# Output projection in three split passes, and token chunks of 352, 352 and 384 columns

## What was changed

The convolution stage and both branches cut the 1088 tokens into three chunks of 352, 352 and 384 columns in three PSUM banks instead of four. ScalarE's copy and sigmoid and VectorE's product, which read these banks, become two instructions each (704 and 384 columns). The output projection is split like the others: w_mix_out once at the start of the stage, slice by slice, and the merged tokens tile by tile, two tiles ahead. The transposed h2 now overwrites mT, the one-hot ring and scratch move into other buffers, and w_sh_down is loaded after the last projection, since the split tokens lie in its room.

```diff
@@ constants and buffers
+WIDE = 352
+THIRDS = ((0, WIDE), (WIDE, 2 * WIDE), (2 * WIDE, TOK))
...
+            self.mix_split = self.alias("mix_split", [P, 2, 2, KT, P], F32R)
...
-            self.hot = self.alias("hot", [P, 16, P + NCOL], F32R)
@@ conv_branch
-            ph = [ps(f"cv_ph{i}", [P, 4, 512]) for i in range(2)]
+            ph = [ps(f"cv_ph{i}", [P, 3, 512]) for i in range(2)]
...
-                return ((0, p[:, 0:3, 0:CH], 0, 3 * CH), (3 * CH, p[:, 3, 0:SEQ - 3 * CH], 3 * CH, SEQ),
-                        (SEQ + 2, p[:, 3, SEQ - 3 * CH:CH], SEQ, TOK))
+                at = 2 * WIDE
+                return ((0, p[:, 0:2, 0:WIDE], 0, at), (at, p[:, 2, 0:SEQ - at], at, SEQ),
+                        (SEQ + 2, p[:, 2, SEQ - at:TOK - at], SEQ, TOK))
...
-                                        for c in range(NCH):
-                                            last = pe.matmul(ph[jj % 2][:, c, 0:CH], wp[jj % 3][pw][:, k, :], h[px][:, k, c * CH:(c + 1) * CH],
+                                        for c, (a, b) in enumerate(THIRDS):
+                                            last = pe.matmul(ph[jj % 2][:, c, 0:b - a], wp[jj % 3][pw][:, k, :], h[px][:, k, a:b],
...
-                                act.copy(cb[s][:, :].rearrange("p (c n) -> p c n", n=CH), ph[(3 * s) % 2][:, :, 0:CH]).then_inc(c_read, 1)
+                                act.copy(cb[s][:, 0:2 * WIDE].rearrange("p (c n) -> p c n", n=WIDE), ph[(3 * s) % 2][:, 0:2, 0:WIDE])
+                                act.copy(cb[s][:, 2 * WIDE:TOK], ph[(3 * s) % 2][:, 2, 0:TOK - 2 * WIDE]).then_inc(c_read, 1)
@@ branch
-                                    for c in range(NCH):
-                                        last = pe.matmul(ph[o][:, c, 0:CH], wp[o][pw][:, k, :], v[px][:, k, c * CH:(c + 1) * CH],
+                                    for c, (a, b) in enumerate(THIRDS):
+                                        last = pe.matmul(ph[o][:, c, 0:b - a], wp[o][pw][:, k, :], v[px][:, k, a:b],
...
-                        act.activation(t[:, :, :], ph[0][:, :, 0:CH], ACT.Sigmoid).then_inc(sig, 1)
+                        for to, of in parts(t, 0):
+                            last_part = act.activation(to, of, ACT.Sigmoid)
+                        last_part.then_inc(sig, 1)
...
+                        out = dst if first else t
+                        for (to, _), (gate, of) in zip(parts(out, 1), parts(t, 1)):
+                            last_part = dve.tensor_tensor(to, gate, of, ALU.mult)
@@ mix_and_route
+        h2T = mT
...
+        one_hots = self.cT_lo[:, :, :].rearrange("p k n -> p (k n)")[:, 0:RING * (P + NCOL)].rearrange("p (i n) -> p i n", i=RING)
+        hp, hc = one_hots[:, :, 0:P], one_hots[:, :, P:P + NCOL]
...
+        m_split = [self.mix_split[:, i] for i in range(2)]
+        PASSES = ((0, 0), (0, 1), (1, 0))
...
+            w_split = (self.cT_lo[:, :, 0:D], self.h_hi[:, :, 0:D])
...
@@ mix_and_route, the queue (SyncE)
-                            for dst, n in ((wg, "w_sh_gate"), (wu, "w_sh_up"), (wdn, "w_sh_down")):
+                            for dst, n in ((wg, "w_sh_gate"), (wu, "w_sh_up")):
...
+                    sp.wait_ge(mixed, NT)
+                    sp.dma_start(wdn[:, :, :], I["w_sh_down"][0].rearrange("(k p) n -> p k n", p=P)).then_inc(sh_down_loaded, 16)
@@ mix_and_route, TensorE
+                        pe.wait_ge(m_lo, t + 1)
                         for k in range(KT):
-                            for h in range(2):
-                                last = pe.matmul(pm[t % 2][:R, h, :], mT[:, k, t * P:t * P + R], w[:, k, h * 512:(h + 1) * 512],
-                                                 start=(k == 0), stop=(k == KT - 1))
+                            if t == 0:
+                                pe.wait_ge(w_lo, k + 1)
+                            for px, pw in PASSES:
+                                for h in range(2):
+                                    last = pe.matmul(pm[t % 2][:R, h, :], m_split[px][:, t % 2, k, 0:R], w_split[pw][:, k, h * 512:(h + 1) * 512],
+                                                     start=(k == 0 and (px, pw) == PASSES[0]),
+                                                     stop=(k == KT - 1 and (px, pw) == PASSES[-1]))
@@ mix_and_route, ScalarE
+                    def split_m(t):
...
+                        act.copy(m_split[0][:, t % 2, :, 0:R], mT[:, :, t * P:t * P + R]).then_inc(m_hi, 1)
...
+                    split_m(0)
+                    act.wait_ge(w_loaded, 16)
+                    for k in range(KT):
+                        act.copy(w_split[0][:, k, :], w[:, k, :]).then_inc(w_hi, 1)
+                    split_m(1)
...
                         act.activation(r[:R, t:t + 1], m[:R, t:t + 1], ACT.Sqrt).then_inc(rt, 1)
+                        if t + 2 < NT:
+                            split_m(t + 2)
@@ mix_and_route, VectorE
+                    def split_m(t):
...
+                        dve.wait_ge(m_hi, t + 1)
+                        dve.tensor_tensor(m_split[1][:, t % 2, :, 0:R], mT[:, :, t * P:t * P + R], m_split[0][:, t % 2, :, 0:R].bitcast(F32),
+                                          ALU.subtract).then_inc(m_lo, 1)
...
+                    split_m(0)
+                    for k in range(KT):
+                        dve.wait_ge(w_hi, k + 1)
+                        dve.tensor_tensor(w_split[1][:, k, :], w[:, k, :], w_split[0][:, k, :].bitcast(F32), ALU.subtract).then_inc(w_lo, 1)
+                    split_m(1)
                     dve.wait_ge(bc_loaded, 96)
                     for t in range(NT):
                         norm(t)
+                        if t + 2 < NT:
+                            split_m(t + 2)
```

More of the change, by code:

```diff
@@ L913, in pieces @@
                 p = ph[half]
-                return ((0, p[:, 0:3, 0:CH], 0, 3 * CH), (3 * CH, p[:, 3, 0:SEQ - 3 * CH], 3 * CH, SEQ),
-                        (SEQ + 2, p[:, 3, SEQ - 3 * CH:CH], SEQ, TOK))
+                at = 2 * WIDE
+                return ((0, p[:, 0:2, 0:WIDE], 0, at), (at, p[:, 2, 0:SEQ - at], at, SEQ),
+                        (SEQ + 2, p[:, 2, SEQ - at:TOK - at], SEQ, TOK))
             def cut(ap, n):
-                return ap.rearrange("p (c n) -> p c n", n=CH) if n == 3 * CH else ap
+                return ap.rearrange("p (c n) -> p c n", n=WIDE) if n == 2 * WIDE else ap
             with nc.Block() as block:
@@ L1093, in branch, with parts @@
             wp = [[sb(f"mg_{name}_{o}_{n}", [P, KT, P], F32R) for n in ("hi", "lo")] for o in ("gate", "out")]
-            t = sb(f"mg_{name}_t", [P, NCH, CH])
-            ph = [ps(f"mg_{name}_ph{i}", [P, 4, 512]) for i in range(2)]
+            t = sb(f"mg_{name}_t", [P, TOK])
+            ph = [ps(f"mg_{name}_ph{i}", [P, 3, 512]) for i in range(2)]
+            def parts(v, o):
+                at = 2 * WIDE
+                return ((v[:, 0:at].rearrange("p (c n) -> p c n", n=WIDE), ph[o][:, 0:2, 0:WIDE]),
+                        (v[:, at:TOK], ph[o][:, 2, 0:TOK - at]))
             with nc.Block() as block:
@@ L1182, in step @@
                         dve.wait_ge(sig, i + 2)
-                        dst = mT[:, bass.ds(i, 1), :].rearrange("p k (c n) -> p (k c) n", n=CH)
+                        dst = mT[:, bass.ds(i, 1), :].rearrange("p k n -> p (k n)")
+                        out = dst if first else t
+                        for (to, _), (gate, of) in zip(parts(out, 1), parts(t, 1)):
+                            last_part = dve.tensor_tensor(to, gate, of, ALU.mult)
                         if first:
-                            dve.tensor_tensor(dst, t[:, :, :], ph[1][:, :, 0:CH], ALU.mult).then_inc(y, 1)
+                            last_part.then_inc(y, 1)
                         else:
-                            dve.tensor_tensor(t[:, :, :], t[:, :, :], ph[1][:, :, 0:CH], ALU.mult).then_inc(summed, 1)
+                            last_part.then_inc(summed, 1)
                             dve.wait_ge(summed, i + 1)
-                            dve.tensor_tensor(dst, dst, t[:, :, :], ALU.add).then_inc(y, 1)
+                            dve.tensor_tensor(dst, dst, t[:, :], ALU.add).then_inc(y, 1)
                         if not last:
@@ L1219, in mix_and_route @@
         self.first_w = [self.kept_sem(f"ex_w{i}") for i in range(3)]
+        sh_down_loaded = S("sh_w_down")
         sh_loaded, sh_prod, sh_sig, sh_gated, sh_done = map(S, ("sh_w", "sh_prod", "sh_sig", "sh_gated", "sh_done"))
-        con, mT, h2T = self.con, self.mT, self.h2T
+        con, mT = self.con, self.mT
+        h2T = mT
         place_x = self.place_x
-        hp, hc = self.hot[:, :, 0:P], self.hot[:, :, P:P + NCOL]
         RING = 16
+        one_hots = self.cT_lo[:, :, :].rearrange("p k n -> p (k n)")[:, 0:RING * (P + NCOL)].rearrange("p (i n) -> p i n", i=RING)
+        hp, hc = one_hots[:, :, 0:P], one_hots[:, :, P:P + NCOL]
+        m_hi, m_lo, w_hi, w_lo = map(S, ("mx_m_hi", "mx_m_lo", "mx_w_hi", "mx_w_lo"))
```

(19 more changed lines are left out.)

## The computation

```python
gate_b, gate_c, x_conv, q, k, v, g_conv, g_attn = jnp.split(h @ w_in, offsets, axis=-1)
u = gate_c * x_conv
y_conv = (gate_b * causal_conv(u_ext, w_conv)) @ w_conv_out
y_attn = o @ w_attn_o
merged = jax.nn.sigmoid(g_conv) * y_conv + jax.nn.sigmoid(g_attn) * y_attn
mix = merged @ w_mix_out
x = x + g1 * mix
h = rms_norm(x) * (1 + sc2) + sh2
top_idx, top_w = route(h, w_router, router_bias)
ffn = swiglu(h, w_sh_gate, w_sh_up, w_sh_down) + routed_experts(h, top_idx, top_w, ...)
```

## Baseline

| what | value |
|---|---|
| time, median of 3 runs | 2313.77 us (2312.01 to 2320.36) |
| the profiled execution, its own time | 2313.41 us |
| its span in the trace | 2311.6 us |
| busy share of the span: TensorE, VectorE, ScalarE | 96%, 52%, 42% |
| DMA, mean over the span | 167 GB/s |
| granted TensorE clock, mean | 0.979 |
| convolution matmuls, 272 columns each, 2304 records | 353.1 us busy |
| output projection matmuls, 288 records | 128.2 us busy |
| first and last start of the output projection's matmuls | 1046.2 and 1189.3 us |

### Profiler output for the unedited kernel

One profiled execution on the slowest core, in us unless ns is written; L12 is line 12 of the kernel. 1 busy time (PEld: TensorE's weight loads), 2 busy tenths in 40 slices (PEclk: granted clock), 3 DMA queues, 4 the chain that ended last, 5 costly groups with the idle time before them and its releaser, 6 DMA issues. The chain is left out here.

```text
span 2311.6 us, 43990 instructions
## 1 busy us (share of the span) xinstructions
PE 2209.9 (96%) x12958; PEld 1840.0 (80%) x12959; DVE 1211.6 (52%) x2094; ACT 977.2 (42%) x1746; POOL 474.5 (21%) x532
## 2 busy tenths in 40 slices
PE   5999999999999989999999799999999999999988
PEld 2767669999999989994557688888878888878763
DVE  4633673111332331213557665667777777777866
ACT  3312883121111121111220465667766676666752
POOL 1300000000000000000000234354544444444540
PEclk8999899999999999999999899999999999999999
DMA  7350201112111101125211587889989999988976
GB/s 286 145 211 10 91 1 46 45 45 64 46 45 38 35 19 45 45 79 217 103 53 74 202 255 238 278 261 294 294 268 302 299 314 292 296 292 293 322 234 211
DMA packets 147262, 386.57 MB, mean 167 GB/s; under 512 B 21420, under 2 KB 85748, under 8 KB 122628
## 3 DMA queue, kind: packets, MB, share of 16 engines
q1 hardware_dynamic: 117220, 307.02, 36.4%
q0 software_dynamic: 29808, 78.05, 14.5%
q10 hardware_dynamic: 176, 0.75, 0.1%
HBM read 349.34 MB, written 70.07 MB: 181 GB/s over the span
## 5 line engine op out<-in xcount | busy, mean ns | idle before, releaser
L2055 DVE TENSOR_TENSOR ex_wgu_lo<-ex_stage_gu,ex_wgu_hi (+1 forms) x256 | 296.7, 1221 | 52.4 <-ACT ex_wgu_hi L1981 52.2
L1904 PE MATMUL ex_pgu<-ex_wgu_hi,ex_xT_hi 128*128 (+1 forms) x784 | 315.4, 402 | 8.8 <-DVE ex_xT_lo L2067 8.6
L1837 POOL COPY ex_index_gather<-place_x 128x1 int32 (+1 forms) x101 | 103.9, 1028 | 1049.9 <-issue 1049.9
L1904 PE MATMUL ex_pgu<-ex_wgu_hi,ex_xT_lo 128*128 (+1 forms) x784 | 308.5, 394 | 0.0
L1904 PE MATMUL ex_pgu<-ex_wgu_lo,ex_xT_hi 128*128 (+1 forms) x784 | 308.0, 393 | 0.0
L1981 ACT CAST ex_wgu_hi<-ex_stage_gu (+1 forms) x256 | 249.5, 1047 | 51.8 <-DMA ex_stage_gu<-in_w_exp_up 26.7
L1826 POOL DMA_INDIRECT sum_rows<-ex_y,ex_index_scatter x98 | 173.5, 1771 | 396.5 <-issue 315.1
L966 PE MATMUL cv_ph<-fourth_r,cv_split 128*128 128x272 f32 x1536 | 225.1, 289 | 2.1 <-DVE cv_split L1011 2.1
L966 PEld LDWEIGHTS cv_ph<-fourth_r,cv_split 128*128 128x128 f32 x1536 | 205.5, 189 | 2.2 <-DVE cv_split L1011 2.2
L1904 PEld LDWEIGHTS ex_pgu<-ex_wgu_hi,ex_xT_hi 128*128 128x128 f32 x784 | 148.8, 190 | 40.4 <-issue 10.3
L1904 PEld LDWEIGHTS ex_pgu<-ex_wgu_hi,ex_xT_lo 128*128 128x128 f32 x784 | 148.0, 189 | 31.6
(11 more groups left out here) (326 smaller groups left out, 4044.3 us busy)
## 6 DMA issues: line engine op xcount, KB each, us to landing
ex_stage_gu<-in_w_exp_gate SPq DMA_DIRECT2D x64, 1024.0 KB, 7.4
ex_stage_gu<-in_w_exp_up SPq DMA_DIRECT2D x64, 1024.0 KB, 10.5
ex_stage_dn<-in_w_exp_down SPq DMA_DIRECT2D x64, 1024.0 KB
front_room<-in_w_ada SPq DMA_DIRECT2D x26, 512.0 KB, 6.0
w_ahead<-in_w_in SPq DMA_DIRECT2D x24, 512.0 KB, 3.8
third<-in_w_ada SPq DMA_DIRECT2D x16, 512.0 KB, 8.7
early_late<-in_w_in SPq DMA_DIRECT2D x16, 512.0 KB, 3.8
front_room<-in_w_in SPq DMA_DIRECT2D x3, 2048.0 KB, 12.3
```

The lines of the kernel that those rows point to most:

```text
L1904: last = pe.matmul(pgu[:, :], xT[a][:, k, :], w, start=(k == 0 and (a, c) == PASSES[0]), stop=(k == KT - 1 and (a, c) == PASSES[-1]))
L2055: dve.tensor_tensor(gu_piece(1, slot, q), gu_raw(slot, q), gu_piece(0, slot, q).bitcast(F32), ALU.subtract).then_inc(gu_lo, 1)
```

## Forecast, written ahead of the run

TensorE was taken to set the pace before the experts. Chunks 10 us plus projection 24 less 4 at its start gave 30 us, and 2 more for partly hidden loads: 2282 us, 2273 to 2294 in 8 of 10 cases.

## On the chip

Faster: a run takes 1.3% less time than it did.

The changed kernel takes 2285.35 us (median of 4 runs, 2283.0 to 2286.66) against 2314.66 us (2312.01 to 2320.36) of the kernel before: the ratio is 0.9865, 95% interval 0.9836 to 0.9894. That is 29.3 us, where 32 were forecast. The profiled execution of the changed kernel has a span of 2284.9 us and took 2286.66 us by itself.

A forecast was written before the change was run, and what follows sets the result against it.

The forecast's parts named there:

- Chunks, predicted at 10 us: Convolution and both branches: three matmuls take 493 ns instead of 500 per slice and pass, 10 us less in all.
- 2 more for partly hidden loads: Convolution and branches: longer chunks may hide weight loads in the 272-column fixed part, up to 20 us; 2 us counted.
- Projection, predicted at 24 us over the tiles, less 4 at the start: Output projection: a tile takes 13.8 instead of 16.4 us, 24 us over nine; the start adds about 4 us.
- costs about 4 us, given once: Output projection start: rounding of the first tile, its rest and the first weight slice add about 4 us.
- VectorE hardly binds: Output projection: VectorE's new subtraction brings it to 13.3 us per tile, just under TensorE's 13.8.
- The rival, TensorE at half its clock through the whole projection: Output projection: longer start and VectorE's pace double its 99 us, ending about 2380 us; slower by over 0.5% got 0.02.
- The experts, predicted at no change: Experts' stage: it and the late w_sh_down load do not change the forecast sum.

## Review

### Why the prediction was right

The forecast was 2282 us (2273 to 2294), 32 us faster; measured were 2285.35 against 2314.66 us, 29.3 us faster.

**The main cause.** About two thirds of the gain in the traces is the output projection: a plain float32 matmul of 512 columns occupied TensorE for about 855 ns, and the three split passes that replace it take 3 x 227 = 681 ns. The timeline of the kernel before shows the two records of each such matmul, here of the last tile, by their weight loads: six distances in 2.57 us, 428 ns each.

```profile
1186.27 0.14 PEld L1374 LDWEIGHTS mx_pm<-fourth,mT 128*64 128x64 f32 x1 [0.29 <-issue]
...
1188.84 0.14 PEld L1374 LDWEIGHTS mx_pm<-fourth,mT 128*64 128x64 f32 x1 [0.29 <-issue]
```

In the traces the time from the last addition of the convolution branch to the last tile's residual fell from 145.4 to 122.6 us. With the projection put in alone it was 122.8 us and the kernel took 2298.9 against 2318.1 us. The other third is the chunks: 12.1 us in branches and convolution, and with them alone the kernel took 2304.7 against 2318.1 us. By the medians of these two runs the shares are 19.2 and 13.4 us.

**Chunks, predicted at 10 us.** The step drew a line through 125.0 ns for 272 columns and 228.9 ns for 512 and read 493 ns for the new group against 500. It held: 493 ns in the convolution stage, 487 ns in the convolution branch (493 there in the repeated execution). The sum came out 2 us larger because two of the groups were off the line: the new one took 487 ns in the convolution branch of this execution, and the old one took 503 ns, not 500, in the attention branch (there the new one took 493). With 384, 576 and 384 groups in the attention branch, the convolution and the convolution branch that makes 3.8 + 4.0 + 5.0 = 12.8 us, against 12.1 measured. TensorE's timeline of the kernel before, attention branch, seven groups of four in 3.52 us:

```profile
500.67 0.67 PE L1141 MATMUL mg_at_ph<-fourth_r,mg_at_gate_hi 128*128 128x272 f32 x4
...
504.19 0.66 PE L1141 MATMUL mg_at_ph<-hT_r,mg_at_gate_hi 128*128 128x272 f32 x4
```

**"2 more for partly hidden loads".** This term was mis-explained, and its number fits by luck: with chunks of 512, 512 and 64 columns the 64 cost 115 ns, so a weight load, if that is the bound, ends at 115 and 272 columns at 125 were already beyond it. What the change saves is the fixed part of one matmul of four, about 12 ns; what that part consists of is open. The Trainium skill, "TensorE: Matmul & The Clock Gate", section "Back-to-back issue gap", gives an isolated distance of N / 2.4 + 2.5 ns. By that formula, as an estimate, the fourth matmul costs 2.5 ns and the chunks save 3.4 us in all. The traces disagree on the size and nearly agree on the slope: with float32r operands 272 columns come 12 ns and 512 columns 14 to 16 ns above N / 2.4, and the group of 352, 352 and 384 comes 11 to 13 ns above it per matmul.

**Projection, predicted at 24 us over the tiles, less 4 at the start.** The estimate for a tile was 13.8 us, measured 13.59; before it was 16.4. Eight distances fell from 126.8 to 104.2 us, 22.6 us. The start did begin 3.6 us later, as forecast ("costs about 4 us, given once"), but the first residual followed the start of the last addition by 18.4 us against 18.6 before, so the first tile won back the whole delay. Its shorter passes give 16 x (855 - 681) ns = 2.8 us of that. The rest is the granted clock, which the forecast left out here: in both kernels TensorE started this stage at the lower of its two levels, after a gap in its work (2.97 us before, 6.59 us changed). The windows view shows it, for the kernel before and the changed one:

```profile
1046.21:1051.98 5.77, 5.77 (x7) 2.50 (x8) 0.48 (x4) 0.00 (x0) 0.00 (x0) 0.50 1.02 414
```

```profile
1038.20:1042.20 4.00, 4.00 (x10) 3.13 (x11) 4.00 (x4) 4.00 (x6) 0.00 (x0) 0.50 1.02 410
```

How long that stretch lasts varies between executions: over the first 8 us of these matmuls the granted clock was 0.64 in this execution of the kernel before, but 0.79 in its repeat and with only the chunks changed. From the last addition to the last residual the three took 145.4, 144.2 and 144.2 us, while the split projection took 122.5 to 122.8 us in four traces. So the stage gained 22.8 us in this pair and about 21.5 us in the others, where the sum said 20; the 1.3 us between them are chance.

**"VectorE hardly binds".** That step held, with little to spare. The chain was put at 13.3 us per tile; with two of the three passes left out VectorE set the pace, at 13.25 us. Against TensorE's 13.59 that leaves 0.34 us per tile in the tiles with a routing choice.

**The rival, TensorE at half its clock through the whole projection.** It didn't happen in the changed kernel: past the start, over three tiles, TensorE was busy without a gap and the granted clock 1.00. It was not far-fetched, though: with only one of the three passes multiplied, where TensorE has gaps, the granted clock over two tiles was 0.63. The Trainium skill, "TensorE: Matmul & The Clock Gate", section "What's actually happening", has the same two levels, 1.2 and 2.4 GHz, for an array that is cold or warm; the trace agrees in that the granted clock was 0.50 right after the gap at the start of this stage and 1.00 in the tiles without gaps.

**The experts, predicted at no change.** Up to the experts the traced pair gained 35.6 us, more than forecast. The experts' stage came out 8.2 us longer and what follows it 0.7 us, which leaves 26.8 us between these two executions. That isn't shown to be the change: repeated, the same kernel had 953.3 instead of 962.2 us there and took 2274.5 us, and the kernel before 957.8 instead of 954.0 us. The difference of 8.9 us between the two executions of the changed kernel is TensorE idle about 2 us longer and at half its clock about 13.5 us longer. The other executions behind the median of 29.3 us were not traced, so how much of the distance from 35.6 to 29.3 is this scatter stays open. The stage varied by up to 13 us over eight executions, as much as the chunks gained, and the prediction had that only in its range. That the total came within 3 us of the forecast is therefore partly luck: the steps ahead of the experts gained more than forecast, and the experts gave some of it back.

### What to carry to other kernels

Price a matmul by the distance between starts in a timeline, not by its record's duration, and put it together from a part that goes with the columns, a fixed part per matmul, and a least distance for one with weights of its own; of the three cuts tried here, the fewest nearly equal chunks that fit were the fastest and the one with a short rest the slowest. A plain float32 product can be slower than three passes of rounded parts, but the splitting moves work to the engines beside TensorE: add it to their chain per tile, waits included, and compare that with TensorE's new pace. Where a long stage behind the change scatters by more than the gain, compare the stages that the change touches, or the medians of several runs, and repeat a profile before a loss in an untouched stage is believed.

### What the runs showed of the hardware

- A float32r matmul of 64 columns with its own weights takes 115 ns of TensorE's time; 272 take 125, 512 between 227 and 229 ns, all at the full clock. The line between the last two gives 160 for 352 and 173 for 384, which fits the 493 ns measured for two of 352 and one of 384.
- The same instructions differ a little between executions and stages: a group of 352, 352 and 384 took 487 or 493 ns, and four of 272 took 500 or 503 ns, with nothing waiting in between.
- A plain float32 matmul of 512 columns takes about 855 ns, 25% more than the three float32r passes, at the full clock.
- After the gap ahead of the output projection the granted clock was 0.50 for the first 5.8 us of its matmuls in the kernel before and the first 4.0 us in the changed one. TensorE was then busy without a gap, and the clock rose to 1.00.
- In the experts' stage, which no kernel here changed, the time from its first to its last hi-hi matmul ran from 951.0 to 964.1 us over eight executions. TensorE's idle time and half of its time at the lower clock level make up all but 4 us of that spread.
